# An SBUF tile for the gated product of a SwiGLU FFN, in place of its PSUM bank

## The diff under test

The tile `o_low` (2 x 64 columns) grows to `gated32` (2 x 320 columns), of which attention goes on using the first 64. VectorE writes the gated product there and no longer into PSUM; ScalarE's rounding and VectorE's subtraction read it from there. TensorE waits, before it overwrites an up bank, for the product (`s_a32`) and no longer for the lo part (`s_al`). Since there is one SBUF buffer for each chunk, VectorE waits before a product for the lo part of the tile before (`s_al`).

```diff
-        o_low_t = sb("o_low", [P, 2, VD])
+        gated32 = sb("gated32", [P, 2, 320])
-        o_low = o_low_t[:, :, :]
+        o_low = gated32[:, :, 0:VD]
...
-                        for i, (name, done, read) in enumerate((("w_gate", s_g, s_sil), ("w_up", s_u, s_al))):
+                        for i, (name, done, read) in enumerate((("w_gate", s_g, s_sil), ("w_up", s_u, s_a32))):
...
-                        act.activation(act_ring(half, j % 4)[0][:, c * 320:(c + 1) * 320], ps[:, 2 + c, 0:320], ACT.Copy).then_inc(s_ah, 1)
+                        act.activation(act_ring(half, j % 4)[0][:, c * 320:(c + 1) * 320], gated32[:, c, :], ACT.Copy).then_inc(s_ah, 1)
...
-                        up = ps[:, 2 + c, 0:320]
-                        dve.tensor_tensor(up, up, stage[:, c * 320:(c + 1) * 320], ALU.mult).then_inc(s_a32, 1)
+                        if n >= 2:
+                            dve.wait_ge(s_al, n - 1)
+                        dve.tensor_tensor(gated32[:, c, :], ps[:, 2 + c, 0:320], stage[:, c * 320:(c + 1) * 320], ALU.mult).then_inc(s_a32, 1)
...
-                        dve.tensor_tensor(lo, ps[:, 2 + c, 0:320], hi.bitcast(F32), ALU.subtract).then_inc(s_al, 1)
+                        dve.tensor_tensor(lo, gated32[:, c, :], hi.bitcast(F32), ALU.subtract).then_inc(s_al, 1)
```

## The program it belongs to

```python
h = _rmsnorm(x, g_pre_ffn[l]) * (1 + sc2) + sh2
f = (jax.nn.silu(h @ w_gate[l]) * (h @ w_up[l])) @ w_down[l]
x = x + ga2 * _rmsnorm(f, g_post_ffn[l])
```

## The kernel as it stood

| | |
|---|---|
| Runs, us | 3688.33, 3695.55, 3703.55 |
| The profiled execution | 3688.33 us, span 3686.5 us, mean granted TensorE clock 0.958 |
| TensorE busy | 3355.3 us (91%) |
| VectorE, ScalarE, GpSimd busy | 1568.9 us, 1031.3 us, 1397.0 us |
| Elementwise ops of the FFN | 176 each of lines 1272, 1668, 1279, 1674 |

### Profiler output for the unedited kernel

One profiled execution on the slowest core, in us unless ns is written; L12 is line 12 of the kernel. 1 busy time (PEld: TensorE's weight loads), 2 busy tenths in 40 slices (PEclk: granted clock), 3 DMA queues, 4 the chain that ended last, 5 costly groups with the idle time before them and its releaser, 6 DMA issues. The chain is left out here.

```text
span 3686.5 us, 48829 instructions
## 1 busy us (share of the span) xinstructions
PE 3355.3 (91%) x19532; PEld 3021.7 (82%) x19532; DVE 1568.9 (43%) x2807; ACT 1031.3 (28%) x2298; POOL 1397.0 (38%) x804
## 2 busy tenths in 40 slices
PE   4997888878999999999988978887999999999996
PEld 2987777767899998889988767776789999899996
DVE  3115677763333333533333155877333333352223
ACT  2323455563200101210014234777330010121001
POOL 2210587830454454455530302000045444455441
PEclk7998899989999999999999988998999999999998
DMA  6204544432322223322222134111232222232221
GB/s 207 70 22 143 152 141 142 152 104 75 120 80 69 75 74 81 115 80 81 75 71 99 56 119 131 26 38 61 75 118 77 75 75 69 86 120 92 80 75 63
DMA packets 397728, 337.90 MB, mean 92 GB/s; under 512 B 107192, under 2 KB 325000, under 8 KB 397504
## 3 DMA queue, kind: packets, MB, share of 16 engines
q1 hardware_dynamic: 249808, 233.18, 20.7%
q10 hardware_dynamic: 147696, 101.61, 9.4%
HBM read 282.87 MB, written 51.87 MB: 91 GB/s over the span
## 5 line engine op out<-in xcount | busy, mean ns | idle before, releaser
L581 POOL TENSOR_SCALAR w_hi<-raw 128x1024 fp32r<-128x1024 f32 (+2 forms) x400 | 437.3, 1093 | 2181.3 <-PE ps L598 2048.1
L583 POOL TENSOR_TENSOR w_lo<-raw,w_hi 128x1024 fp32r<-128x1024 f32 (+2 forms) x400 | 967.3, 2418 | 33.3
L596 PE MATMUL ps<-ht_lo,w_hi 128*128 128x320 f32 x2816 | 873.0, 310 | 4.9 <-DVE ht_lo L1359 3.0
L597 PE MATMUL ps<-ht_hi,w_lo 128*128 128x320 f32 x2816 | 871.2, 309 | 0.0
L598 PE MATMUL ps<-ht_hi,w_hi 128*128 128x320 f32 x2816 | 871.1, 309 | 0.0
L596 PE MATMUL ps<-w_lo,ht_hi 128*128 128x512 f32 (+2 forms) x2040 | 784.9, 385 | 59.2 <-DVE ht_lo L1359 24.3
L597 PE MATMUL ps<-w_hi,ht_lo 128*128 128x512 f32 (+2 forms) x2040 | 779.0, 382 | 0.0
L598 PE MATMUL ps<-w_hi,ht_hi 128*128 128x512 f32 (+2 forms) x2040 | 778.3, 382 | 0.0
L596 PEld LDWEIGHTS ps<-ht_lo,w_hi 128*128 128x128 f32 x2816 | 529.7, 188 | 8.1 <-DVE ht_lo L1359 3.8
L597 PEld LDWEIGHTS ps<-ht_hi,w_lo 128*128 128x128 f32 x2816 | 529.9, 188 | 1.5
L598 PEld LDWEIGHTS ps<-ht_hi,w_hi 128*128 128x128 f32 x2816 | 529.6, 188 | 0.0
(11 more groups left out here) (127 smaller groups left out, 3683.3 us busy)
## 6 DMA issues: line engine op xcount, KB each, us to landing
raw<-in_w_gate_dram SPq DMA_DIRECT2D x88, 512.0 KB, 3.8
raw<-in_w_up_dram SPq DMA_DIRECT2D x88, 512.0 KB, 3.8
raw<-in_w_down_dram SPq DMA_DIRECT2D x88, 512.0 KB, 3.5
raw<-in_w_mod_dram SPq DMA_DIRECT2D x80, 512.0 KB, 4.1
x_rows<-tokm ACTq DMA_DIRECT2D x30, 512.0 KB, 5.0
x_old<-x_rows ACTq DMA_DIRECT2D x30, 512.0 KB, 4.3
kv_rows<-stage ACTq DMA_DIRECT2D x20, 512.0 KB, 3.3
tokm<-kv_rows ACTq DMA_DIRECT2D x30, 320.0 KB, 4.2
```

Source lines behind the costliest of these rows:

```text
L581: pool.tensor_scalar(hi, r, 1.0, 0.0, ALU.mult, ALU.add).then_inc(s_whi, 1)
L583: pool.tensor_tensor(lo, r, hi.bitcast(F32), ALU.subtract).then_inc(s_w, 1)
L596: pe.matmul(out, lhs[0], rhs[1], start=first, stop=False)
L597: pe.matmul(out, lhs[1], rhs[0], start=False, stop=False)
```

## Measured

The edit cost 3.0% of the run time.

The changed kernel takes 3808.57 us (median of 4 runs, 3807.23 to 3813.9) against 3695.39 us (4 runs): ratio 1.0303, 95% interval 1.0285 to 1.0321. It is slower by 3%; 3810 us was forecast, 3776 to 3845 the range. Eleven further executions of the changed kernel took 3796.88 to 3816.68 us.

A forecast was written before the change was run, and what follows sets the result against it. The FFN was taken as bound by TensorE's matmuls, so only its waits count. Terms 84.2 + 6.3 + 7.2 + 5.1 + 12 = 115 us on 3688.33 gave 3803, forecast 3810 us as median; range 3776 to 3845.

The forecast's parts named there:

- The wait that the change removes is worth nothing: TensorE, FFN: waiting for the product instead of the lo part gains nothing, as no up matmul waited.
- The added wait, the product's place, ScalarE's read: FFN: VectorE's wait on its old lo part, the product in SBUF and ScalarE's rounding from SBUF were each taken as 0.
- The subtraction with two SBUF inputs is held by GpSimd: VectorE, FFN: lo c0 ends behind GpSimd's line 581, lo c1 behind line 583, at 1352.27 against 1349.63.
- 2.24 us of stall, 2.34 with the restart: TensorE, even tile's `down`: output 2 starts 2.24 us later behind addition 0; the slower first matmul makes it 2.34.
- The list of signs: Expected in the profile after: subtractions of 0.9 to 2.7 us and some 39 TensorE waits for the addition near 2.1 us.
- 36 such stalls: FFN: 36 even tiles share the pattern and lose 2.34 us each, 84.2 us.
- The ends of halves: TensorE waits for lo c1: 2.64 us more in two, 1.9 in one, 0 in the last, 7.2 us; lower clock 5.1 us.
- The three tiles that were late already: Layer 0, half 1, tiles 2, 4, 6, VectorE already late: 2.1 us each, 6.3 us.
- One in five of the new stalls with a fall of the clock: FFN: the clock falls to 1.2 GHz behind 7 of the 36 new stalls, 1.7 us each, 12 us.
- Rival C: FFN: the clock falls at most of the 36 new stalls, 61 us in place of 12, so 3860 us; chance 0.06.
- Rivals A and D: A (0.08): both subtractions get in between lines 581 and 583, 3696 us. D (0.05): lo c0 also behind 583, 3846 us.
- B: FFN: the subtraction isn't held, and reading SBUF and the earlier release save a few tenths, 3694 us; chance 0.03.

The follow-up runs named there:

- a_late_release: The changed kernel with TensorE again waiting for the lo part (`s_al`) before it overwrites an up bank: 3812.34 us, ratio 1.0303 to the kernel before.
- a_lo_from_psum: The changed kernel with the subtraction's first input back in PSUM and TensorE waiting for the lo part: 3697.02 us, ratio 0.9995 to the kernel before.
- b_lo_from_sbuf: The kernel before with only the subtraction's first input changed, to an SBUF tile filled with zeros once: 3807.61 us, ratio 1.0313.
- a_pool_after_lo: The changed kernel with GpSimd's first weight piece waiting for the lo parts, not the up product: 3684.82 us, ratio 0.9979 to the kernel before.
- a_pool_memset: The changed kernel with GpSimd's line 583 replaced by a memset to zero of the same piece: 3631.45 us, ratio 0.9816 to the kernel before.
- b_pool_after_lo: The kernel before with GpSimd's first weight piece waiting for the lo parts, not the up product: 3680.61 us, ratio 0.9953.
- b_all: The kernel before with GpSimd waiting for the lo parts, line 583 in two halves and line 1402 behind the additions: 3659.98 us, ratio 0.9901.

## Afterwards

### Why the prediction was right, point by point

- **The wait that the change removes is worth nothing**: shown by a_late_release. **The added wait, the product's place, ScalarE's read**: shown to be nothing by a_lo_from_psum.
- **The subtraction with two SBUF inputs is held by GpSimd**: shown from both sides by b_lo_from_sbuf and a_pool_after_lo, and that for this form it is GpSimd's reading and not its writing by a_pool_memset.
- **2.24 us of stall, 2.34 with the restart**: measured 2.05 us of idle time (2.07 forecast) and 2.34 us from tile to tile. The list of signs said some 39 waits near 2.1 us; there are 36, and the three late tiles, which the sum had rightly taken apart, wait over 6 us each.
- **36 such stalls**: 35 measure 2.04 or 2.05 us. The other, in layer 0, half 1, tile 20, is 1.29 us, since GpSimd's piece there has 768 columns; I had noted that width only for the end of the half. 83.5 us and not 84.2.
- **The ends of halves**: idle time 4.15, 3.40, 4.15 and 1.61 us against 1.58 or 1.59, so 7.0 us; 7.2 forecast. Behind the second the lower clock lasted longer than the 3.4 us that I took:

```profile
1970.20:1976.20 6.00, 6.00 (x15) 4.65 (x16) 1.32 (x2) 0.00 (x0) 2.31 (x2) 0.50 0.47 123
1447.20:1450.50 3.30, 3.30 (x9) 2.58 (x8) 0.69 (x1) 0.00 (x0) 3.22 (x3) 0.50 0.56 163
```

  (changed kernel, by stretch; the clock is the third number from the end: 1.2 GHz for 6 us behind the second, for 3.3 behind the first.) About 6.5 us and not 5.1.
- **The three tiles that were late already**: this term was mis-sized. The stalls grew from 3.93, 4.21 and 3.93 us to 6.11, 6.41 and 6.10, 2.2 each as forecast within 0.1, but the lower clock behind each lasted longer than before, and I had counted no clock here:

```profile
1523.70:1529.00 5.30, 5.30 (x13) 4.14 (x14) 1.13 (x2) 0.00 (x0) 0.00 (x0) 0.50 0.35 101
1529.20:1568.00 38.80, 38.80 (x240) 36.79 (x238) 20.55 (x21) 10.55 (x18) 18.80 (x10) 1.00 0.35 108
```

  (changed kernel, behind the 6.11 us stall; in the earlier trace rows the first such line is 3.2 us long.) From the restart the clock stayed at 1.2 GHz for 5.5, 5.7 and 6.0 us, against 3.4 us each before. Half of the difference is lost, 3.5 us: 6.6 + 3.5 = 10.1 us and not 6.3. Layer 0, half 1 bears this out: it grew by 29.2 us, of which 15.6 are its seven new stalls, 3.4 two falls of the clock behind them, and 10.1 these three tiles.
- **One in five of the new stalls with a fall of the clock**: 5 of 36 in this execution, 8.5 us and not 12. The profiled executions of b_lo_from_sbuf and a_late_release, with the same 36 stalls, have 9 and 7, so one in five is near the mean of the three. Rival C did not come true: the fall happens, but to few. The same idle time of 2.05 us has both answers, one stretch behind each kind:

```profile
1017.20:1020.40 3.20, 3.20 (x9) 2.42 (x9) 0.69 (x1) 0.00 (x0) 1.97 (x1) 0.50 0.44 132
1062.30:1065.70 3.40, 3.40 (x15) 2.80 (x16) 1.56 (x3) 0.00 (x0) 2.56 (x2) 1.00 0.55 153
```

  What decides between them is left open; no run was made for it.
- **The sum** by the measured terms is 83.5 + 10.1 + 7.0 + 6.5 + 8.5 = 115.6 us, and the spans differ by 118.2 us (3804.7 less 3686.5); the 2.6 us left over lie mostly in the mixer of layer 1 and are within what a mixer varies by. The forecast was 115: two terms too small (3.8 and 1.4 us) and one too large (3.5 us) nearly cancelled, so the closeness of the total is in part luck, while the main term, 84.2 against 83.5, is not.
- **Rivals A and D** did not come true: in the timeline after, lo c1 ends 0.35 us behind line 583, which A excludes, and no second long instruction is waited for, which D needs. **B**: not faster.
- GpSimd's line 583 lasts 2.49 us and ends 2.23 us behind lo c0, near the 2.26 us of the row. Had a whole instruction of 2.41 us followed lo c0, it would have lasted about 2.67.

### What to carry to other kernels

Before an operand of a VectorE instruction is moved from PSUM to SBUF, look at whether the other input is in SBUF too and at what GpSimd reads at that moment: the operation then ends only behind GpSimd's instruction, here after up to 2.7 us in place of 0.49. Two inputs in SBUF are not the only case: line 1402, with one tile and one column, was held too, even by a memset. A share of busy time doesn't show this; what shows it is a maximum far above the median in the view by line, and a neighbour in GpSimd's timeline that ends just before. If the two can't be kept apart in data, keep them apart in time (start GpSimd behind the instruction that is in a hurry) or cut GpSimd's instruction shorter.

### What the runs showed of the hardware

- A 0.49 us subtraction with both inputs in SBUF lasted up to 2.70 us beside GpSimd, and 0.48 to 0.50 us whenever one input was in PSUM (528 such subtractions, 176 each in the kernel before, a_lo_from_psum and b_pool_after_lo: 478 to 495 ns).
- The hold is mutual: GpSimd's line 581, started while the held lo c1 was still running, took 1.29 us and not 1.05.
- A GpSimd memset (0.95 us for 1024 columns) did not hold a subtraction with two SBUF inputs; an instruction that reads SBUF did. The same memset did hold line 1402, which scales one tile by a column: 1.32 us in place of 0.75.
- Not expected: the kernel before lost time to the same thing elsewhere. The three edits of b_all gave 1%, and with a GpSimd instruction that reads nothing the mixer of layer 0 was 51 us shorter. Part of that may be the shorter instruction itself (0.95 us against 2.41), which these runs don't tell apart.
